# Group norm of three retention heads placed between projection tiles, last head's rows last in the output projection, zeros stored in ten parts

## The diff under test

The group norm is done head by head. For heads 0 to 2 each of its steps stands after a tile of the loop (`NORM_TILE`, `SCALED_TILE`); for head 3 the steps stand between the first blocks of the output projection. The mean and the variance of a head are each made by two products: four matmuls with a column of 1/512 into four column groups of a bank, a copy to SBUF by ScalarE, and one matmul of a matrix of ones with it, so that every partition holds the sum; root and reciprocal are done on that for each head. For heads 0 to 2, gate and gain are multiplied into `oT` tile by tile after the scaling. The output projection is cut into other blocks, whose order leaves the rows of head 3 (k 12 to 15) of the first four output tiles, and before them those of head 2, for later. The zeros are stored in ten parts, each after a piece of the dense SwiGLU's weights has been used. The constants keep their width: two entries are replaced by room that is written over.

```diff
-               ("cos", NT), ("sin", NT), ("dmask", RH * 256), ("dout", 2 * RH), ("osel", NS), ("mean_gn", P), ("ones", P), ("col_gn", 64), ("col_hg", 64), ("hsel", NS), ("rowsel", 8 * P),
+               ("cos", NT), ("sin", NT), ("dmask", RH * 256), ("dout", 2 * RH), ("osel", NS), ("room", 96), ("ones", P), ("col_gn", 64), ("col_hg", 64), ("hsel", NS), ("work", 4 * NT),
...
+NORM_TILE = {}
+for _h, _tiles in enumerate(((18, 21, 22, 25), (27, 29, 30, 33), (37, 38, 40, 41))):
+    for _kind, _t in zip(("mup", "mu", "vap", "var"), _tiles):
+        NORM_TILE[(_kind, _h)] = _t
+SCALED_TILE = {28: 0, 34: 1, 42: 2}
+GATES = {10: (8, 9), 11: (10,), 12: (11,), 9: ()}
+NORM_BANK = {("mup", 0): 4, ("mu", 2): 4, ("var", 2): 4, ("mup", 3): 4, ("vap", 3): 4, ("mu", 3): 6, ("var", 3): 6}
+
+
+def norms_after(t, *kinds):
+
+    return [(kind, h) for kind, h in NORM_TILE if NORM_TILE[(kind, h)] == t and kind in kinds]
 
...
+            add((name, NORM_BANK.get(name, 5)))
 
     for t in range(8 * RH + 16):
         retention_fills(t)
-    for h in range(RH):
-        add((("mu", h), (4, 5, 7, 6)[h]))
-    add((("var", 0), 4))
-    for h in range(RH):
-        add((("rs", h), (5, 6, 7, 4)[h]))
+    for kind in ("mup", "mu", "vap", "var"):
+        add(((kind, RH - 1), NORM_BANK[(kind, RH - 1)]))
...
-        sqg = [part(arena, 12672, 4, NT), part(arena, 13728, 2, NT), part(ring, scratch + UNITS * 1024, 2, NT)]
-
-        def square_of(h, e):
-            return sqg[1 + e // 2][:, e % 2, :] if h % 2 else sqg[0][:, e, :]
+        o_sq = cc("work").rearrange("p (e t) -> p e t", e=4)
+        group_std = part(ring, (HI_SLOT + 1) * PIECE + 7680, NT)
...
-        for i in range(8):
-            for k in (0, 8):
-                blocks.append((("wo", i), ("rwo", i // 2), 0, 256, 16, P * (i % 2), k, k + 8, 0))
+        W0 = len(blocks)
+        for i, k0, k1 in [(i, 0, 8) for i in range(4)] + [(i, 8, 12) for i in range(4)] + \
+                [(0, 12, 16), (1, 12, 16), (2, 12, 16), (4, 0, 8), (3, 12, 16), (4, 8, 16)] + \
+                [(i, k0, k0 + 8) for i in range(5, 8) for k0 in (0, 8)]:
+            blocks.append((("wo", i), ("rwo", i // 2), 0, 256, 16, P * (i % 2), k0, k1, 0))
...
             filled(pool, ("sot", RH - 1))
+            pool.wait_ge(scaled_ok, RH)
             nc.gpsimd.memset(hq_pad, 0.0).then_inc(hq_zero, 1)
             nc.gpsimd.memset(zeros, 0.0).then_inc(zero_ok, 1)
             pool.wait_ge(zero_ok, 1)
-            nz = YROWS // P
-            pool.dma_start(y_scr[:, :].rearrange("(t p) d -> p t d", p=P),
-                           zeros.to_broadcast([P, nz, D])).then_inc(zero_stored, 16)
-
             def load_h(h):
                 if h >= HUNITS:
                     pool.wait_ge(hu_out[h % HUNITS], 16 * (h // HUNITS))
@@ -897,6 +905,11 @@
 
             for h in range(HUNITS):
                 load_h(h)
+            by_tile = y_scr[:, :].rearrange("(t p) d -> p t d", p=P)
+            for c in range(ZERO_PARTS):
+                consumed(pool, LAST_BLOCK[("fgu", c)])
+                w = YROWS // P // ZERO_PARTS
+                pool.dma_start(by_tile[:, w * c:w * c + w, :], zeros.to_broadcast([P, w, D])).then_inc(zero_stored, 16)
...
+            def norm_part(kind, h):
+
+                filled(act, (kind, h))
+                frees(A.copy(std[:, :], bank((kind, h))[:, 0:NT]), (kind, h))
+
+            def norm_square(h):
+
+                freed(act, ("mu", h))
+                A.activation(o_sq, oT[:, 4 * h:4 * h + 4, :], ACT.Square).then_inc(sq_ok, 1)
+
+            def norm_root(h):
+
+                filled(act, ("var", h))
+                if h:
+                    act.wait_ge(scaled_ok, h)
+                frees(A.activation(group_std, bank(("var", h))[:, 0:NT], ACT.Sqrt, bias=eps_g), ("var", h))
+
+            def head_high(h):
+
+                A.copy(o_hi[:, 4 * h:4 * h + 4, :], oT[:, 4 * h:4 * h + 4, :]).then_inc(o_hi_ok, 1)
+
...
+                for _, hd in norms_after(t - 1, "mu"):
+                    norm_square(hd)
...
-            for h in range(RH):
-                freed(act, ("mu", h))
-                if h == 1:
-                    act.wait_ge(s_store, 16 * RH)
-                if h > 1:
-                    act.wait_ge(sq_summed, h - 1)
-                if h % 2:
-                    A.activation(sqg[1], oT[:, 4 * h:4 * h + 2, :], ACT.Square)
-                    A.activation(sqg[2], oT[:, 4 * h + 2:4 * h + 4, :], ACT.Square).then_inc(sq_ok, 1)
-                else:
-                    A.activation(sqg[0], oT[:, 4 * h:4 * h + 4, :], ACT.Square).then_inc(sq_ok, 1)
-            filled(act, ("var", 0))
-            frees(A.activation(std[:, :], bank(("var", 0))[:, 0:NT], ACT.Sqrt, bias=eps_g), ("var", 0))
-
-            for h in range(RH):
-                freed(act, ("rs", h))
-                A.copy(o_hi[:, 4 * h:4 * h + 4, :], oT[:, 4 * h:4 * h + 4, :]).then_inc(o_hi_ok, 1)
-            for i in range(8):
-                ahead(("wo", i))
-                freed(act, ("wo", i))
-                gain_high(1, h_hi, i)
-                if i % 2:
-                    square(1, i // 2)
+                for kind, hd in norms_after(t, "mup", "vap", "var"):
+                    if kind == "var":
+                        norm_root(hd)
+                    else:
+                        norm_part(kind, hd)
+                if h == RH and j in (5, 9, 13):
+                    act.wait_ge(gated_ok, j // 4)
+                    head_high(j // 4 - 1)
+            last = RH - 1
+            norm_part("mup", last)
+            for n in range(W0, F0):
+                if n == W0:
+                    norm_square(last)
+                    A.activation(table_mark[:, 0:1], eps_n, ACT.Sqrt)
+                    norm_part("vap", last)
+                if n == W0 + 3:
+                    act.wait_ge(scaled_ok, RH)
+                    head_high(last)
+                high_part(n + FPL)
+                if n == W0:
+                    norm_root(last)
+                if block_closes(n):
+                    i = blocks[n][0][1]
+                    freed(act, ("wo", i))
+                    gain_high(1, h_hi, i)
+                    if i % 2:
+                        square(1, i // 2)
...
-                    act.wait_ge(zero_stored, 16)
+                    act.wait_ge(zero_stored, 16 * ZERO_PARTS)
...
-            def gate_gain(j):
+            def o_head(h):
+                return oT[:, 4 * h:4 * h + 4, :]
+
+            def gate(j):
 
                 dve.wait_ge(g_silu, j + 1)
-                V.tensor_scalar(gT[:, j, :], gT[:, j, :], vec[:, VEC["gn"] + j:VEC["gn"] + j + 1], None, ALU.mult)
+                gain = vec[:, VEC["gn"] + j:VEC["gn"] + j + 1]
+                if j < 4 * RH - 4:
+                    i = V.scalar_tensor_tensor(out=oT[:, j, :], in0=oT[:, j, :], scalar=gain, in1=gT[:, j, :],
+                                               op0=ALU.mult, op1=ALU.mult)
+                else:
+                    i = V.tensor_scalar(gT[:, j, :], gT[:, j, :], gain, None, ALU.mult)
+                if j % 4 == 3:
+                    i.then_inc(gated_ok, 1)
+
+            def centred(h):
+
+                filled(dve, ("mu", h))
+                frees(V.tensor_tensor(o_head(h), o_head(h), bank(("mu", h))[:, 0:NT].unsqueeze(1).to_broadcast([P, 4, NT]),
+                                      ALU.subtract), ("mu", h))
+
+            def normalized(h):
+
+                freed(dve, ("var", h))
+                link(V.reciprocal(group_std, group_std))
+                V.tensor_tensor(o_head(h), o_head(h), group_std.unsqueeze(1).to_broadcast([P, 4, NT]), ALU.mult)\
+                    .then_inc(scaled_ok, 1)
+
+            def head_low(h):
+
+                dve.wait_ge(o_hi_ok, h + 1)
+                V.tensor_tensor(o_lo[:, 4 * h:4 * h + 4, :], o_head(h), o_hi[:, 4 * h:4 * h + 4, :].bitcast(F32),
+                                ALU.subtract).then_inc(o_ok, 1)
...
-                    if j:
-                        gate_gain(j - 1)
+                if t in SCALED_TILE and h == RH:
+                    normalized(SCALED_TILE[t])
+                if h == RH and j:
+                    for g_ in GATES.get(j, (j - 1,)):
+                        if g_ % 4 == 0 and g_ < 4 * RH - 4:
+                            dve.wait_ge(scaled_ok, g_ // 4 + 1)
+                        gate(g_)
+                if h == RH and j in (6, 10):
+                    head_low(j // 4 - 1)
...
+                for _, hd in norms_after(t, "mu"):
+                    centred(hd)
+                if t in SCALED_TILE and h < RH:
+                    normalized(SCALED_TILE[t])
+
+            gate(4 * RH - 1)
+            last = RH - 1
+            centred(last)
+            pending = []
+            for n in range(W0, F0):
+                i = blocks[n][0][1]
+                if n == W0 + 1:
+                    dve.wait_ge(gated_ok, RH)
+                    dve.wait_ge(sq_ok, RH)
```

(115 more changed lines are left out.)

## What the kernel has to compute

```python
def retention_mixer(h, w_in, gn_g, w_out, s0, pos):
    proj = h @ w_in
    q, k, v, g = jnp.split(proj, [RET_QK, 2 * RET_QK, 2 * RET_QK + RET_V], axis=-1)   # 1024, 1024, 2048, 2048
    ...
    o, s = retention_scan(q, k, v, s0)                       # 4 heads of 512 values each
    mu = jnp.mean(o, axis=-1, keepdims=True)
    var = jnp.mean(jnp.square(o - mu), axis=-1, keepdims=True)
    on = (o - mu) * lax.rsqrt(var + GN_EPS) * gn_g.reshape(RET_HEADS, RET_DV)
    o = jax.nn.silu(g) * on.reshape(bsz, l, RET_V)
    return o @ w_out, s                                      # w_out: 2048 x 1024
```

## Baseline

| | before |
|---|---|
| median of 3 runs | 1617.21 us (1615.65 to 1617.38) |
| the profiled execution | 1614.76 us, span 1613.0 us |
| TensorE busy | 1567.0 us (97%) |
| VectorE busy | 669.4 us (41%) |
| ScalarE busy | 422.4 us (26%) |
| chain that ended last | PE 84%, DVE 8%, ACT 2%, issue 1%, DMA 1% |

### Its profile

The page is one execution under the profiler, slowest core; times in us unless marked ns, Lnnn a source line. Parts: engine busy times, 40 slices in busy tenths (PEclk is TensorE's granted clock), DMA queues, the critical chain, the costliest instruction groups (busy, mean ns, idle before and its releaser), DMA issues.

```text
span 1613.0 us, 32455 instructions
## 1 busy us (share of the span) xinstructions
PE 1567.0 (97%) x14505; PEld 933.3 (58%) x14505; DVE 669.4 (41%) x1028; ACT 422.4 (26%) x608; POOL 80.9 (5%) x108
## 2 busy tenths in 40 slices
PE   7999998999999998999999999999999999999997
PEld 7888887999999988883333333333333333333332
DVE  6566567576655899643131201201312012012124
ACT  4444544444445475731000000010000000100001
POOL 1122211000000012001000000000000000000001
PEclk9999999999999999999999999999999999999999
DMA  9577879544555445369999999999999999999993
GB/s 353 211 280 288 291 257 393 193 158 162 171 169 204 157 157 171 112 274 345 426 424 399 429 422 401 426 405 413 425 400 430 411 401 426 417 410 418 397 428 115
DMA packets 135546, 514.96 MB, mean 319 GB/s; under 512 B 6316, under 2 KB 57716, under 8 KB 127092
## 3 DMA queue, kind: packets, MB, share of 16 engines
q1 hardware_dynamic: 115092, 447.93, 70.2%
q0 software_dynamic: 15824, 57.97, 9.8%
q10 hardware_dynamic: 4496, 7.02, 1.2%
HBM read 472.43 MB, written 40.47 MB: 318 GB/s over the span
## 4 chain that ended last, share of the span: by engine, by line
PE 84%; DVE 8%; ACT 2%; issue 1%; DMA 1%; POOL 0%; ACTq 0%; DVEq 0%
PE ps L1903 83%; DVE ring_low_parts L1337 1%; DVE ring L1386 1%; PE ps L2049 1%; DVE ring L1640 1%; ACT ring_low_parts L978 1%; DMA ring<-in_state_retention 1%; DVE arena L1630 1%; DVE ring L1613 0%; DVE ring L1612 0%; DVE ring L1585 0%; DVE arena L1332 0%; DVE arena L1493 0%; DVE arena L1564 0%; ACT ring L1101 0%
## 5 line engine op out<-in xcount | busy, mean ns | idle before, releaser
L1903 PE MATMUL ps<-ring,expert_x_turned 128*32 128x448 f32 x5376 | 508.1, 539 | 0.2 <-DVE expert_x_turned L1787 0.2
L1903 PEld LDWEIGHTS ps<-ring,expert_x_turned 128*32 128x32 f32 x5376 | 174.9, 110 | 330.6 <-issue 330.6
L1903 PE MATMUL ps<-normed_high,ring_low_parts 128*128 128x264 f32 x1344 | 269.0, 291 | 7.0 <-DVE arena L1332 3.0
L1903 PE MATMUL ps<-ring,expert_hidden_turned 128*32 128x512 f32 x2496 | 269.3, 592 | 0.0
L978 ACT CAST ring_low_parts<-ring 128x1024 fp32r<-128x1024 f32 (+2 forms) x180 | 180.0, 1001 | 240.5 <-PE ps L1903 239.1
L1337 DVE TENSOR_TENSOR ring_low_parts<-ring,ring_low_parts 128x1024 fp32r<-128x1024 f32 (+2 forms) x180 | 207.9, 1163 | 76.6 <-ACT ring_low_parts L978 76.6
L1831 DVE TENSOR_TENSOR expert_arena<-expert_arena,ps 128x1344 f32<-128x1344 f32 x16 | 24.9, 1554 | 500.7 <-PE ps L1903 500.7
L1903 PEld LDWEIGHTS ps<-normed_high,ring_low_parts 128*128 128x128 f32 x1344 | 218.4, 191 | 8.8 <-issue 3.6
L1903 PEld LDWEIGHTS ps<-ring,expert_hidden_turned 128*32 128x32 f32 x2496 | 81.1, 110 | 185.8 <-issue 185.8
L1903 PE MATMUL ps<-normed_low,ring_low_parts 128*128 128x264 f32 x640 | 163.1, 289 | 0.0
L1903 PE MATMUL ps<-h_parts,ring_low_parts 128*128 128x264 f32 x1056 | 130.0, 285 | 0.2 <-DVE h_parts L1321 0.2
(11 more groups left out here) (286 smaller groups left out, 1227.1 us busy)
## 6 DMA issues: line engine op xcount, KB each, us to landing
ring<-in_moe_w_gate SPq DMA_DIRECT2D x64, 1792.0 KB, 13.8
ring<-in_moe_w_down SPq DMA_DIRECT2D x48, 2048.0 KB, 16.5
ring<-in_moe_w_up SPq DMA_DIRECT2D x48, 1792.0 KB, 14.3
expert_piece_slot<-in_moe_w_up SPq DMA_DIRECT2D x16, 1792.0 KB, 15.1
ring<-in_ret_w_in SPq DMA_DIRECT2D x8, 2048.0 KB, 11.3
ring<-in_state_retention POOLq DMA_DIRECT2D x32, 512.0 KB, 7.3
out_ret_s<-ring POOLq DMA_DIRECT2D x32, 512.0 KB, 4.2
ring<-in_hg_w_in SPq DMA_DIRECT2D x8, 2048.0 KB, 7.7
```

What stands on the lines that cost most here:

```text
L1903: return nc.tensor.matmul(out, lhsT, rhs, start=first, stop=last)
```

## Forecast, written ahead of the run

TensorE was taken to bound the kernel before and after the group norm, where the chain walks between engines. Saving 22.2 - 5.4 - 1.8 - 2.5 = 12.5 us gave 1604.7 us, range 1600.5 to 1611.5.

## Measured

Run time went down by 0.58%.

| | before | after |
|---|---|---|
| median, same chip | 1616.43 us (1615.37 to 1617.38) | 1605.10 us (1603.80 to 1605.39) |
| profiled execution, span | 1613.0 us | 1602.0 us |
| TensorE busy | 1567.0 us | 1556.6 us |
| granted clock over the span | 0.993 | 0.994 |
| loop of tiles ends (head 3's first mean product) | 244.0 us | 255.4 us |

The ratio is 0.9942, with a 95% interval of 0.9930 to 0.9953: faster, by 9.4 us as the runs are paired (7.6 to 11.3 us) and by 11.3 us between the medians. Forecast were 1604.7 us and 12.5 us.

The account below looks back on a forecast made before the run.

Parts of the forecast that it names:

- The stretch of the norm leaves the path: Between loop of tiles and output projection: 25.1 us less 3.0 us of projection matmuls already inside, so 22.2 us saved.
- the eight blocks: Output projection blocks that need no head 3, about 17 us; the last head's long steps fit behind them.
- The products among the tiles: Loop of tiles, heads 0 to 2: four products a head at 0.45 us each, 5.4 us added where TensorE has no room.
- Waits behind VectorE and ScalarE: Stage that takes on the norm's steps: 2.5 us added for waits behind VectorE and ScalarE, which changes its function table more often.
- The zeros (nothing): Zeros' stores spread into a stage that TensorE bounds: given no gain or cost.
- The strongest way to be slower: Among the tiles: all twelve products find operands 1.5 us late, 18 us together, time 1620 us; slower overall had chance 0.04.

## Afterwards

### Why the prediction was right, and which of its steps were not

**Main cause.** The kernel is faster because the group norm no longer stands between the retention tiles and the output projection: TensorE works while VectorE and ScalarE do it. From the end of the loop of tiles to the first matmul of the SwiGLU it was 70.5 us (244.0 to 314.5) and is 50.3 us (255.4 to 305.7). That is 20.2 us gained, and the loop, which took in the steps of heads 0 to 2, gives 11.35 us of it back; another 2.1 us were gained just ahead of the experts, by luck (below). Both halves were tried. With the norm of heads 0 to 2 left out altogether the kernel took 1595.63 us, a ratio of 0.9881 to the kernel before where the change has 0.9942, and its loop ended 0.4 us before the old time. With only the projection's blocks back in their old order, so that head 3's steps are again waited for, it was slower than before, ratio 1.0028.

**The stretch of the norm leaves the path (22.2 us, less 1.8 us for head 3's products): right.** 20.4 us was forecast and 20.2 us measured. That the last head's steps hide behind the blocks that don't need it was right too: TensorE's chain is unbroken from 255.36 us on, while head 3's low part was ready at 271.9 us, 3.4 us before the first matmul on its rows. The prediction called the eight blocks ahead of those rows about 17 us; they are 144 matmuls, 17.9 us at its 0.124 us. The order of the blocks is worth 13.9 us by itself.

**The products among the tiles (5.4 us): too small.** They were priced at 0.45 us each. The tiles move by 0.77 us for a product in four column groups and 0.45 us for one with the matrix of ones, so 3 x 2 x (0.77 + 0.45) = 7.3 us. The price was taken from an expert stage that does nothing but such products; here each stands alone between full-width matmuls. Doing all twelve twice cost 2.6 us more (ratio 0.9958, 0.9942 to 0.9975, beside 0.9942), not 7.3 us: a second one behind the first costs 0.36 to 0.45 us, and some fall into waits. The 7.3 us is therefore a reading of two traces, and not shown by a run to the last tenth.

**Waits behind VectorE and ScalarE (2.5 us): near as a net number, too small as named.** From 100 us to the end of the loop TensorE waited for 7.6 us instead of 4.8 us, 2.8 us more. But its waits behind VectorE and ScalarE rose by 4.1 us, from 2.6 to 6.7 us, and 0.9 us of "issue" came on top. What brought the net down is that the 2.2 us of waits for loads of the retention states are gone, a gain that the prediction did not have. By then the tiles stand some 8 us later, which probably gives the loads the time they lacked; with the norm of heads 0 to 2 left out the tiles stand at their old times, and such waits are back, 2.5 us.

**Luck in the sum.** For the loop 5.4 + 2.5 = 7.9 us was forecast and 11.35 us measured, 3.4 us too little. Of that, 2.1 us came back where the prediction did not look: from the SwiGLU's first matmul to the experts' first it is 415.6 us instead of 417.8 us. The distance between the starts of the ScalarE casts of weights in the two traces is the same within 0.1 us at 375 us and at 703 us (times of the kernel before; 0.7 us off at most between), though one stretch of lower clock more lies there before the change. The difference stands in the last few microseconds ahead of the experts: the same 72 matmuls take 5.78 us before and 4.09 us after, because a stretch of lower clock lies on them only before. Before, then after, each with its row of busy time:

```profile
724.65 5.78 PE L1903 MATMUL ps<-expert_arena 128*32 128x256 f32 x72
724.00:732.00 8.00, 8.00 (x80) 3.91 (x78) 4.67 (x20) 4.79 (x7) 0.00 (x0) 0.79 1.01 422
```

```profile
715.32 4.09 PE L1975 MATMUL ps<-expert_arena 128*32 128x256 f32 x72
714.00:722.00 8.00, 7.75 (x90) 3.91 (x93) 6.17 (x22) 6.75 (x9) 0.00 (x0) 1.00 1.01 424
```

The kernel before with ten parts has that stretch too, and none of the profiled kernels with the norm moved has it; why is open. 20.2 - 11.35 + 2.1 = 11.0 us is the difference of the spans.

**The zeros (nothing): right for the kernel before, wrong as a statement on the change.** With the zeros in ten parts alone the kernel before kept its time (ratio 0.9995). But with everything else of the change and one store, the kernel took 1625.82 us, ratio 1.0077, and with the one store moved into the SwiGLU stage 1614.56 us, ratio 0.9997. The two parts of the change don't add: 0 alone, and 9 to 22 us with the other. In the kernel before, the store was issued at 248.29 us, took 29.5 us and so lay beside the norm, where TensorE used no new weights for some 20 us. The last piece of the output projection was asked for at 278.40 us, just behind it, and landed in 8.9 us; only the HGRN2 states landed late (30.2 us), and nothing waited for them. The two requests (start, us, engine, line):

```profile
248.29 1.31 POOL L889 DMA_DIRECT2D y_scr<-ring  x1 [0.30 <-POOL ring L886]
278.40 0.37 SPq L783 DMA_DIRECT2D ring<-in_ret_w_out  x1
```

In the changed kernel with one store, the store was issued at 271.12 us, once head 3 is scaled, and the piece was asked for at 278.10 us, in the midst of it: it landed after 32.0 us instead of 9.1 us, and TensorE waited 18.6 us. The prediction looked at the bandwidth of the stage that the parts went to; it did not ask what the store would do if it stayed. The time came out right because the change had seen to it.

The strongest way to be slower, twelve products that each come 1.5 us late, didn't happen: the longest new waits are 2.1 and 1.6 us, one each.

### What to carry to other kernels

- A serial stretch can hide more than the work in it: here a long transfer beside it cost nothing as long as the stretch also held back the next request for weights. Before closing a gap, list the transfers that lie in it and the loads that will meet them afterwards.
- Cut a long store into parts that fit between the loads of the stage and tie each to a step of the computation: here ten parts of 1 MB cost nothing (from the SwiGLU's first matmul to its down projection 133.0 us with them, 133.3 us in the kernel before) and one of 10 MB cost 9 to 22 us.
- If the last of several independent parts of a contraction is late, put its rows last over several output tiles, not over one; and count work that moves under a full engine at its price there, not at its price in a stage of its own kind.

### What the runs showed of the hardware

**A load beside a large store gets much less than half.** In the changed kernel with one store, the weights came in packets of 8.39 MB / 8288 = 1.01 KB and the store and state loads in packets of 12.65 MB / 3184 = 3.97 KB. From 284 to 302 us, with both under way (queue, packets, MB, share of 16 engines):

```profile
q0 software_dynamic: 1456, 5.96, 80.5%
q1 hardware_dynamic: 1453, 1.49, 23.2%
```

The two queues moved as many packets each, so the weights had a fifth of the bytes: 1.49 MB in 18 us, 83 GB/s, beside 331 GB/s. The load of 2.1 MB would take 25 us at that rate, as an estimate, and from 278 to 282 us, just behind its request, none of its packets ran; it took 32.0 us, almost the 33.8 us of the store of 10 MB. The Trainium skill ("DMA: Bandwidth & Descriptors", section "Queues, rings and completion order") says that each DMA engine goes round its queues by packets; this trace agrees, 1456 packets to 1453.

**Waiting costs twice.** While TensorE waited for the late piece (18.6 us, until 311.33 us) its clock fell, and it was at the lower level for 20.5 us in all, some 5 us of it with TensorE at work again. Busy time by stretch of the changed kernel with one store:

```profile
292.00:318.00 26.00, 7.38 (x43) 7.20 (x43) 6.61 (x9) 7.02 (x10) 0.00 (x0) 0.61 1.05 397
```

TensorE was busy for 7.38 of 26 us, at a mean granted clock of 0.61. The same was seen with the projection's blocks in their old order (10.79 us busy of 20, clock 0.66). The Trainium skill ("TensorE: Matmul & The Clock Gate", Part 1) says that the clock is gated by how busy the array has been; these rows agree. The short stretches at the lower level in the loop, one in the kernel before and two after the change, came with TensorE busy for 6.89 and 7.07 of 8 us around two of them and 3.76 of 6 us around the third; what sets them off is left open. One cost 1.6 us in the loop and 1.7 us ahead of the experts, and one more of them between 375 and 703 us, where TensorE also waited for VectorE, left no trace in the time.
